# Second filter's tiles made between the token tiles of the first inverse transform, in buffers of their own, the first query projection ahead of that transform, and the last sums of bins on VectorE

## The chip, the cores and the metric

One core of a Trainium2 chip runs the whole program. TensorE (PE) multiplies matrices and writes PSUM, VectorE (DVE) and ScalarE (ACT) read PSUM and the on-chip memory SBUF, GpSimd (POOL) works on SBUF here, and SyncE (SP) issues the DMAs. Each engine runs its own list of instructions in order; semaphores tie the lists together. The metric is the device time of one execution in microseconds (us), as the median of several runs; the profile shows a single further execution.

## The reference, cut to what matters

The model has two layers. Each has a mixer with three branches (a long convolution called Hyena, a state space model, and windowed attention), gates and an output projection, and a feed-forward part. The change lies in the Hyena branch and in the projections beside it:

```
def long_conv(u, hf, hb, bias):
    k = jnp.concatenate([hf, jnp.zeros((1, C), F32), hb[:0:-1]], axis=0)
    spec = jnp.fft.rfft(uf, n=2 * L, axis=1) * jnp.fft.rfft(k, axis=0)[None]
    y = jnp.fft.irfft(spec, n=2 * L, axis=1)[:, :L]
    return (y + uf * bias.astype(F32)).astype(u.dtype)

def hyena_branch(hy_in, p):
    hc = dwconv(hy_in, p['hy_conv_w'], p['hy_conv_b'])
    v, x1, x2 = jnp.split(hc, 3, axis=-1)
    filt = hyena_filters(L, p)
    z = x1 * long_conv(v, filt[:, 0, 0], filt[:, 0, 1], p['hy_bias'][0])
    return x2 * long_conv(z, filt[:, 1, 0], filt[:, 1, 1], p['hy_bias'][1])
```

So there are two long convolutions, one after the other. Each needs the spectrum of its filter (two halves, forward and backward in time, 512 channels) and the spectrum of its input, their complex product, and an inverse transform. The filters come from a small network and an exponential decay, and do not depend on the tokens.

## The kernel before

The 128 prompt and 512 latent tokens are handled as 640 columns, or as five token tiles of 128. Layers run one after the other (`for l in range(DEPTH)`), and every engine's list is written out by hand. The transforms are matmuls with constant tables. PSUM is four slots of 1024 columns; `take` (L593) hands out the slot that was taken longest ago and makes PE wait until the reader of what lay in it, VectorE ("V") or ScalarE ("S"), is done; with `reuse` it takes the slot of a named tile instead.

The part around the change, in PE's order (L1241 to L1348), for each layer:

- Twelve tiles of the Hyena projection, `hy_project(0)` to `(11)`, 48 matmuls each (`dense_parts`, L669). Tiles 0 to 3 are v, 4 to 7 are x1, 8 to 11 are x2. ScalarE starts a short convolution over tokens of each (`conv_first`, L2132) and VectorE ends it in four instructions (`conv`, L1553 and L1556). Between tiles 7 and 8 stand the forward transforms: of the first filter (`edges` L1183/L1184, `filter_transform`, L1191) and of v (`transform`, L1191).
- The first inverse transform, five token tiles "z1" (L1267 to L1277). Tile 0, two matmuls of 512 columns, needs the product of the prompt's bins. Tiles 1 to 4, four matmuls each (L1273, L1275), need all products (`product_ready`). The first of them takes the PSUM slot of Hyena tile 8, the next the slots of tiles 9, 10 and 11.
- The second filter's five tiles (`filter_tile(1, c)`, L1170, two matmuls over 64 rows), with `q_projection(0)` behind the third; then `q_projection(1)`, in the PSUM slot of the first query tile, which ScalarE must have emptied (`q_kept(0)`, L2165).
- The forward transforms of the second filter and of the second input x1·z1 (`edges("K", 1, ..)` waits for the last filter tile), `q_projection(2)` and `(3)`, keys and values, then `product_ready(1)` and the second inverse transform "hyY" (L1324 to L1331), and the attention.

VectorE's list beside it: `spectrum(i)` (L1733) builds the input's bins, then makes four complex products per convolution, in two pairs a = 0 and 1. A product is four multiplications and two additions of 128 x 512 elements. Behind the second come the low half of Hyena's weight tile 11 (`tile_lo`, L588). After `spectrum(0)`: the convolutions of tiles 8 to 11, `tile_lo` of query tiles 0 and 1, five multiplications x1·z1 (L1812), five filter tiles (`filter_tile`, L1715 to L1727; the first two have two more instructions for the bias), `tile_lo` of query tiles 2 and 3, the split of the key and value weights (L549), `spectrum(1)`.

The sums and differences of the four products of each convolution are shared (L2413 to L2421, L1791 to L1793): GpSimd makes four for a = 0 and two for a = 1 (`op`, L2397), VectorE the other two (name "Y sums"). PE's `product_ready` waits for both. GpSimd also makes eight sums of filter bins per convolution earlier on.

ScalarE makes the decays of the second filter (`decays`, L2145, L2146) only once the last z1 tile is done, because `fsum` lies where the product's sums Yr are still being read; from the third tile on it waits for VectorE's tile two before, since `hb_tmp` has two buffers.

SP loads weights into two raw buffers, in the order of `blocks`; a load waits until the block two before it was used. Query block 1 waits for `tile_lo` of Hyena tile 11, the key and value block for that of query tile 1, the first gate block for that of query tile 3.

Of the kernel before, what the change touches and what calls it, by code (L numbers as in the profile page):

```python
# [5 lines left out]
ALU = mybir.AluOpType  # L6
# [250 lines left out]
def programs(nc, A, O, env):  # L257
# [74 lines left out]
    fsum = arena[:, 7680:10240].rearrange("p (c n) -> p c n", c=NT)  # L332
    fdif = arena[:, 10240:12800].rearrange("p (c n) -> p c n", c=NT)
    Yr, Ys = fsum, fdif
    Kr = arena[:, 12800:15360].rearrange("p (c n) -> p c n", c=NT)
    Ks = arena[:, 15360:17920].rearrange("p (c n) -> p c n", c=NT)
# [10 lines left out]
    hb_tmp = [arena[:, 14720:15232], arena[:, 15232:15744]]  # L347
# [9 lines left out]
    prod_a, prod_b = arena[:, 17920:18432], arena[:, 18432:18944]  # L357

# [14 lines left out]
    Y_parts = [((U_c, U_s), (T_c, T_s)), ((Kr[:, 1, :], Ks[:, 1, :]), (Kr[:, 2, :], Ks[:, 2, :]))]  # L373
# [605 lines left out]
    with nc.Block() as block:  # L979

        @block.tensor
        def _(pe):
# [48 lines left out]
            for l in range(DEPTH):  # L1031
# [142 lines left out]
                def q_projection(o):  # L1174

                    pe.wait_ge(vector_done, Vc["tile lo", "q", o])
                    s = take(pe, "S", "q", o, reuse=(l, "q", 0) if o == 1 else None)
                    Tn(dense_parts(pe, s, tile_parts("q", o), 0, h2).then_inc(tensor_done, 1), "q", o)
# [16 lines left out]
                def filter_transform(i):  # L1195

                    for kind, rhs in (("cos", fsum), ("sin", fdif)):
# [4 lines left out]
                    waved(s, 0, "cos", fsum, 0)  # L1202
                    Tn(waved(s, 512, "sin", fdif, 0).then_inc(tensor_done, 1), "K", i, "first")
                    s = take(pe, "S", "K", i, "rest")
                    waved(s, 0, "cos", fdif, 1, -3)
                    Tn(waved(s, 512, "sin", fsum, 1, -3).then_inc(tensor_done, 1), "K", i, "rest")
# [11 lines left out]
                def product_ready(i):  # L1218
                    pe.wait_ge(pool_done, Gp["Y", i, 1])
                    pe.wait_ge(vector_done, Vc["Y sums", i])  # L1220
# [30 lines left out]
                edges("K", 0, fsum, fdif, "S")  # L1251
# [5 lines left out]
                for o in range(8, 12):  # L1257
                    hy_project(o)

                for c in range(NT):  # L1260
# [4 lines left out]
                    s = take(pe, "V", "z1", c)  # L1265
                    if c == 0:
                        pe.matmul(slot(s)[:, 0:512], K("dft_c_p_t"), Yr[:, 0, :], start=True, stop=False)  # L1267
                        m = pe.matmul(slot(s)[:, 0:512], K("dft_s_p_t"), Ys[:, 0, :], start=False, stop=True)
                    else:
                        parity, j = (c - 1) % 2, (c - 1) // 2  # L1270
                        for a in range(2):
                            at = LH * a + P * j
                            pe.matmul(slot(s)[:, 0:512], K(INVERSE[parity][0], at, at + P), Yr[:, 1 + parity + 2 * a, :],  # L1273
# [1351 lines left out]
```

## Time and profile before

| | us |
|---|---|
| median of 3 runs (2614.25 to 2619.32) | 2614.75 |
| the profiled execution | 2623.04 |
| span of its core, first to last instruction | 2621.2 |
| PE busy in the span | 2530.2 |
| VectorE busy | 1225.5 |
| ScalarE busy | 832.1 |
| GpSimd busy | 231.7 |

How to read it: "busy" is the time in which an engine has an instruction under way. Matmuls are pipelined, so the start of one to the start of the next tells what it costs, and the printed duration is longer by the overlap. A matmul on 32-bit floats shows as two entries of its table or tile (x2). The idle time before an instruction is printed in square brackets with what ended it. Layer 0's part around the change runs from about 255 to 440 us after the start of the span, layer 1's from about 1543 to 1728 us, in the same order and nearly the same steps.

### The profile page before, as it was taken

To read this page: it belongs to the slowest core of one execution; us is meant where nothing else is said; L and a number is where in the kernel's file an instruction comes from. 1 tells how busy PE (TensorE), PEld (TensorE's weight loads), DVE (VectorE), ACT (ScalarE), POOL (GpSimd) and SP (SyncE) were. 2 spreads that over 40 slices of the span, in tenths; PEclk is the share of its full clock that TensorE was granted. 3 is DMA by queue.
4 is the path that set the end of the run, shared out by engine and by line. 5 is a ranking of instruction groups with operands and counts; after the bars stand their busy time and mean duration, and the time that the engine had idled before them with its cause. 6 is when DMAs were issued, how large, how long until landed. Compare 5 with 4: busy or idle time off the path is not lost. (4 is left out here: it accounts for less than half of the span.)

```text
span 2621.2 us, 39110 instructions
## 1 busy us (share of the span) xinstructions
PE 2530.2 (97%) x17091; PEld 2291.3 (87%) x17091; DVE 1225.5 (47%) x1829; ACT 832.1 (32%) x1232; POOL 231.7 (9%) x182
## 2 busy tenths in 40 slices
PE   6989999999999999999999998999999999999997
PEld 4948757899998999999988686769999989999997
DVE  3687778623234322323367777784222352222225
ACT  4433222612235322121364332244222362211122
POOL 0031311001111000000001303200011200000000
PEclk8999999999999999999999999999999999999999
DMA  7331111133433232323214221012332321222221
GB/s 253 105 109 66 42 35 67 39 112 109 121 98 96 80 101 93 101 93 101 81 46 140 70 85 35 19 67 64 114 121 81 113 65 65 84 70 89 65 81 41
DMA packets 215200, 223.88 MB, mean 85 GB/s; under 512 B 29544, under 2 KB 205104, under 8 KB 214134
## 3 DMA queue, kind: packets, MB, share of 16 engines
q1 hardware_dynamic: 215030, 221.38, 26.8%
q8 instruction: 135, 2.21, 0.4%
q14 instruction: 35, 0.29, 0.0%
HBM read 212.71 MB, written 8.65 MB: 84 GB/s over the span
## 5 line engine op out<-in xcount | busy, mean ns | idle before, releaser
L669 PE MATMUL ps<-arena_parts,weights_parts 128*128 128x320 f32 x8768 | 1513.9, 310 | 1.5 <-DVE arena L1556 1.5
L669 PEld LDWEIGHTS ps<-arena_parts,weights_parts 128*128 128x128 f32 x8768 | 1340.0, 188 | 25.5 <-DVE modulation L1454 6.6
L549 DVE TENSOR_TENSOR weights_parts<-weights,weights_parts 128x2048 fp32r<-128x2048 f32 (+2 forms) x134 | 272.0, 2030 | 763.6 <-ACT weights_parts L541 763.6
L669 PE MATMUL ps<-normed_parts,weights_parts 128*128 128x320 f32 x2528 | 575.5, 309 | 0.0
L669 PEld LDWEIGHTS ps<-normed_parts,weights_parts 128*128 128x128 f32 x2528 | 424.6, 188 | 0.0
L541 ACT CAST weights_parts<-weights 128x2048 fp32r<-128x2048 f32 (+2 forms) x134 | 224.3, 1674 | 253.0 <-PE ps L669 145.9
L640 PE MATMUL ps<-arena_parts,weights_parts 128*128 128x320 f32 x768 | 123.2, 315 | 1.9 <-DVE arena_parts L1959 1.9
L2445 POOL TENSOR_TENSOR normed<-normed 128x320 f32<-128x320 f32 (+1 forms) x24 | 28.9, 1203 | 1037.4 <-ACT normed L2348 973.2
L640 PEld LDWEIGHTS ps<-arena_parts,weights_parts 128*128 128x128 f32 x768 | 114.7, 188 | 6.4 <-DVE arena_parts L1959 2.9
L1972 DVE TENSOR_TENSOR act<-arena,ps 128x640 f32<-128x640 f32 x40 | 32.8, 821 | 175.0 <-PE ps L669 175.0
L652 PE MATMUL ps<-arena_parts 128*128 128x320 f32 x448 | 95.8, 320 | 13.7 <-DVE arena_parts L804 9.5
L2331 ACT CAST arena_parts<-act 128x640 fp32r<-128x640 f32 x44 | 31.8, 727 | 238.5 <-DVE act L1972 237.3
L2273 ACT ACTIVATE arena<-ps 128x640 f32<-128x640 f32 x48 | 33.8, 704 | 220.4 <-PE ps L669 220.4
L2438 POOL TENSOR_TENSOR arena<-arena 128x640 f32<-128x640 f32 x32 | 53.8, 1682 | 505.4 <-DVE arena L1923 496.4
L1733 DVE TENSOR_TENSOR arena<-arena 128x512 f32<-128x512 f32 x112 | 93.9, 879 | 1.3
L652 PEld LDWEIGHTS ps<-arena_parts 128*128 128x128 f32 x448 | 74.5, 192 | 17.3 <-DVE arena_parts L804 10.5
L2326 ACT ACTIVATE arena<-ps 128x640 f32<-128x640 f32 x40 | 28.2, 706 | 188.1 <-PE ps L669 187.9
L2390 POOL TENSOR_TENSOR arena<-const,arena 128x1024 f32<-128x1024 f32 x20 | 45.5, 2282 | 314.2 <-ACT weights L2087 252.6
L2179 ACT ACTIVATE arena<-arena 128x385 f32<-128x385 f32 (+2 forms) x80 | 48.7, 610 | 71.6 <-DVE arena L1857 71.3
L1191 PE MATMUL ps<-arena,residual 128*128 128x512 f32 x160 | 69.6, 592 | 0.0
L1991 DVE TENSOR_TENSOR arena<-arena,ps 128x640 f32<-128x640 f32 x32 | 26.3, 822 | 86.6 <-PE ps L669 86.6
L1191 PEld LDWEIGHTS ps<-arena,residual 128*128 128x128 f32 x160 | 30.3, 190 | 37.3 <-issue 35.9
(281 smaller groups left out, 2636.9 us busy)
## 6 DMA issues: line engine op xcount, KB each, us to landing
weights<-in_w_in_dram SPq DMA_DIRECT2D x48, 1024.0 KB, 5.4
weights<-in_ada_w_dram SPq DMA_DIRECT2D x40, 1024.0 KB, 6.5
weights<-in_ffn_w_gate_dram SPq DMA_DIRECT2D x22, 1024.0 KB, 5.4
weights<-in_ffn_w_up_dram SPq DMA_DIRECT2D x22, 1024.0 KB, 5.4
weights<-in_ffn_w_down_dram SPq DMA_DIRECT2D x24, 768.0 KB, 4.2
weights<-in_w_out_dram SPq DMA_DIRECT2D x8, 1024.0 KB, 5.0
residual_dram<-residual SPq DMA_DIRECT2D x2, 2560.0 KB, 12.0
residual<-residual_dram SPq DMA_DIRECT2D x2, 2560.0 KB, 9.4
```

The lines of the kernel that those rows point to most:

```text
L541: Sc(sc.copy(part_view(m, 0), raw_view(n)).then_inc(scalar_done, 1), "hi", m)
L549: Vc(dve.tensor_tensor(part_view(m, 1), raw_view(n), part_view(m, 0).bitcast(F32), ALU.subtract) .then_inc(vector_done, 1), "part", m)
L640: m = pe.matmul(dst, a[:, k, at:at + P], x[k][:, lo:hi], start=k == 0 and i == 0, stop=k == n - 1 and i == 2)
L652: m = pe.matmul(dst, a[:, k, at:at + P], x[k][:, lo:hi], start=k == 0 and i == 0, stop=k == KD - 1 and i == 2)
L669: m = pe.matmul(tokens(s)[0:cols, lo:hi], a[:, k, oc], x[k][:, lo:hi], start=k == 0 and i == 0, stop=k == n - 1 and i == 2)
L1191: m = pe.matmul(slot(s)[:, at:at + 512], K(kind + "_fwd", table, table + P), rhs[:, 1 + abs(r), :], start=r == residues[0], stop=r == resi ...
L1733: Vc(dve.tensor_tensor(out, a, b, how).then_inc(vector_done, 1), *name)
L1972: Vc(dve.tensor_tensor(act[f % 2], ffn_gate[f % 4], tokens(used("fup", f)), ALU.mult) .then_inc(vector_done, 1), "fup", f)
L2179: Sc(sc.activation(with_sink, with_sink, ACT.Exp, scale=-1.0, bias=stat[:, n, g:g + 1], accum_out=stat[:, n, 2 + g:3 + g]).then_inc(scalar ...
L2273: Sc(sc.activation(sig[g % 3], tokens(used("gate", oq, b, o)), ACT.Sigmoid) .then_inc(scalar_done, 1), "gate", oq, b, o)
L2390: Gp(pool.tensor_tensor(dA_tri[:, r, :].rearrange("p (h n) -> p h n", h=HEADS), tri, d, ALU.mult) .then_inc(pool_done, 1), "dA_tri", c, r)
L2438: Gp(pool.tensor_tensor(merged[:, m, :], merged[:, m, :], part[i % 2], ALU.add).then_inc(pool_done, 1), "added", i)
```

## The change

PE's list: `q_projection(0)` moves ahead of the first z1 tile, and takes the oldest slot (that of Hyena tile 8); z1 tile 0 then has the slot of tile 9; z1 tile 1 takes the slot of the query tile (`reuse`); `q_projection(1)` takes the oldest slot. The filter tiles 0 to 3 of the second filter stand one by one between the z1 tiles 1 to 4, the fifth behind the last. `product_ready` waits for VectorE alone.

VectorE's list: all four sums of each pair are made here, right after the pair's products; GpSimd's six per convolution are dropped. Into the last part of `spectrum(0)` move the convolutions of Hyena tiles 8 and 9 and `tile_lo` of query tile 0. The multiplications x1·z1 and the filter tiles alternate. ScalarE empties query tile 0 before the decays, and starts the decays when the products of the first convolution are done, not the last z1 tile; it starts `tile_hi` of query tile 1 at the sums of the first pair.

Buffers: the second filter's sum and difference lie where the first filter's spectrum lay, and the other way round (`area`); its backward half lies in `prod_a` and `prod_b`. No DMA is added or moved in SP's list.

```diff
-    fsum = arena[:, 7680:10240].rearrange("p (c n) -> p c n", c=NT)
-    fdif = arena[:, 10240:12800].rearrange("p (c n) -> p c n", c=NT)
+    area = [arena[:, a:a + 2560].rearrange("p (c n) -> p c n", c=NT) for a in (7680, 10240, 12800, 15360)]
+    fsum, fdif = (area[0], area[2]), (area[1], area[3])
     Yr, Ys = fsum, fdif
+    Kr, Ks = (area[2], area[0]), (area[3], area[1])
+    hb_tmp = [[arena[:, 14720:15232], arena[:, 15232:15744]], [prod_a, prod_b]]
...
# PE
-                    s = take(pe, "S", "q", o, reuse=(l, "q", 0) if o == 1 else None)
+                    s = take(pe, "S", "q", o)
...
-                    pe.wait_ge(pool_done, Gp["Y", i, 1])
-                    pe.wait_ge(vector_done, Vc["Y sums", i])
+                    pe.wait_ge(vector_done, Vc["Y", i, 1])
...
+                q_projection(0)
+
+                def input_tokens(c):
...
-                    s = take(pe, "V", "z1", c)
+                    s = take(pe, "V", "z1", c, reuse=(l, "q", 0) if c == 1 else None)
...
-                for c in range(NT):
-                    filter_tile(1, c)
-                    if c == 2:
-                        q_projection(0)
+                input_tokens(0)
+                for c in range(1, NT):
+                    input_tokens(c)
+                    filter_tile(1, c - 1)
+                filter_tile(1, NT - 1)
                 q_projection(1)
                 pe.wait_ge(vector_done, Vc["fsum", 1, 4])
...
# VectorE, end of spectrum(i)
-                        for n, (yr, ys) in enumerate(Y_parts[a]):
-                            g = 1 + 2 * a + n
-                            complex_product(yr, ys, Yr[:, g, :], Ys[:, g, :], Kr[:, g, :], Ks[:, g, :], "Y", i, a)
-                            if (i, a, n) == (0, 0, 1):
-                                tile_lo(dve, l, "hy", 11)
-                    (_, ys), (_, ys_mirror) = Y_parts[1]
-                    op(Ys[:, 4, :], ys, ys_mirror, ALU.add)
-                    op(Ys[:, 3, :], ys, ys_mirror, ALU.subtract, "Y sums", i)
+                        (yr, ys), (yr_mirror, ys_mirror) = Y_parts[i][a]
+                        g = 1 + 2 * a
+                        complex_product(yr, ys, Yr[i][:, g, :], Ys[i][:, g, :], Kr[i][:, g, :], Ks[i][:, g, :])
+                        if (i, a) == (0, 1):
+                            conv("hy", 9, x2T[:, 1, :], ("conv4", "hy", 9))
+                        g += 1
+                        complex_product(yr_mirror, ys_mirror, Yr[i][:, g, :], Ys[i][:, g, :], Kr[i][:, g, :], Ks[i][:, g, :])
+                        if (i, a) == (0, 0):
+                            tile_lo(dve, l, "hy", 11)
+                        op(Yr[i][:, g - 1, :], yr, yr_mirror, ALU.add)
+                        op(Yr[i][:, g, :], yr, yr_mirror, ALU.subtract)
+                        op(Ys[i][:, g, :], ys, ys_mirror, ALU.add)
+                        op(Ys[i][:, g - 1, :], ys, ys_mirror, ALU.subtract, "Y", i, a)
+                        if (i, a) == (0, 0):
+                            conv("hy", 8, x2T[:, 0, :], ("conv4", "hy", 8))
+                            tile_lo(dve, l, "q", 0)
...
-                for o in range(4):
-                    conv("hy", 8 + o, x2T[:, o, :], ("conv4", "hy", 8 + o))
-                for o in range(2):
-                    tile_lo(dve, l, "q", o)
-                for c in range(NT):
+                def input_tokens(c):
                     dve.wait_ge(tensor_done, Tn["z1", c])
...
-                for c in range(NT):
-                    filter_tile(1, c)
+                conv("hy", 10, x2T[:, 2, :], ("conv4", "hy", 10))
+                input_tokens(0)
+                conv("hy", 11, x2T[:, 3, :], ("conv4", "hy", 11))
+                for c in range(1, NT):
+                    input_tokens(c)
+                    filter_tile(1, c - 1)
+                    if c == 2:
+                        tile_lo(dve, l, "q", 1)
+                filter_tile(1, NT - 1)
...
-                dve.wait_ge(pool_done, Gp["Y", 1, 1])
+                dve.wait_ge(vector_done, Vc["Y", 1, 1])
                 for o in range(4):
                     rope(o)
...
# ScalarE
-                sc.wait_ge(pool_done, Gp["Y", 0, 0])
+                sc.wait_ge(vector_done, Vc["Y", 0, 0])
                 tile_hi(sc, l, "q", 1)
                 conv_first(11)
-                sc.wait_ge(tensor_done, Tn["z1", NT - 1])
+                q_kept(0)
+                sc.wait_ge(vector_done, Vc["Y", 0, 1])
                 for c in range(NT):
                     decays(1, c)
-                q_kept(0)
...
# GpSimd
-                    for a in range(2):
-                        (yr, ys), (yr_mirror, ys_mirror) = Y_parts[a]
-                        g = 1 + 2 * a
-                        pool.wait_ge(vector_done, Vc["Y", i, a])
-                        op(Yr[:, g, :], yr, yr_mirror, ALU.add)
-                        if a == 0:
-                            op(Ys[:, g + 1, :], ys, ys_mirror, ALU.add)
-                            op(Ys[:, g, :], ys, ys_mirror, ALU.subtract)
-                        op(Yr[:, g + 1, :], yr, yr_mirror, ALU.subtract, "Y", i, a)
```

The lines that begin with # name the engine of what follows. Elsewhere `fsum`, `fdif`, `Yr`, `Ys`, `Kr`, `Ks`, `Y_parts` and `hb_tmp` get the index i of the convolution.

## Rows read from the trace of the kernel before

**Rows 1.** Page, busy time, share of span and instructions of TensorE.

```profile
PE 2530.2 (97%) x17091; PEld 2291.3 (87%) x17091; DVE 1225.5 (47%) x1829; ACT 832.1 (32%) x1232; POOL 231.7 (9%) x182
```

**Rows 2.** Waits of PE: line, what ended it, us in total, times, longest.

```profile
PE ps L1267 <- DVE arena L1556: 14.0, 2, 7.0
...
PE ps L669 <- ACT act L2165: 4.3, 2, 2.2
...
PE ps L1324 <- POOL arena L2397: 3.5, 2, 1.8
```

**Rows 3.** Timeline of PE, layer 0: start, us, line, count, [idle before].

```profile
255.38 1.13 PE L1170 MATMUL ps<-weights 64*128 64x512 f32 x4
...
314.87 0.46 PE L669 MATMUL ps<-arena_parts,act_parts 128*128 128x320 f32 x2
...
321.08 0.45 PE L669 MATMUL ps<-arena_parts,act_parts 128*128 128x320 f32 x2
328.52 2.05 PE L1267 MATMUL ps<-arena,const 128*128 128x512 f32 x2 [6.99 <-DVE arena L1556]
...
333.66 1.02 PE L1273 MATMUL ps<-arena,residual 128*128 128x512 f32 x2
334.52 1.02 PE L1275 MATMUL ps<-arena,residual 128*128 128x512 f32 x2
...
367.09 1.02 PE L1183 MATMUL ps<-arena,const 128*128 128x512 f32 x2
```

**Rows 4.** Timeline of PE, layer 1, the same places.

```profile
1608.78 0.45 PE L669 MATMUL ps<-arena_parts,act_parts 128*128 128x320 f32 x2
...
1657.59 1.02 PE L1183 MATMUL ps<-arena,const 128*128 128x512 f32 x2
```

**Rows 5.** Windows: stretch, busy us of PE, PEld, DVE, ACT, POOL, granted clock.

```profile
1649.00:1657.50 8.50, 8.50 (x48) 8.50 (x49) 5.31 (x7) 1.66 (x2) 0.00 (x0) 0.80 0.23 64
...
1728.00:1760.00 32.00, 28.83 (x230) 18.46 (x229) 26.37 (x95) 21.28 (x61) 2.30 (x13) 0.89 0.38 136
```

**Rows 6.** Timeline of VectorE, layer 0, from the second product to the filter tiles.

```profile
306.48 3.83 DVE L1733 TENSOR_TENSOR arena<-arena 128x512 f32<-128x512 f32 x6
...
311.48 14.46 DVE L1733 TENSOR_TENSOR arena<-arena 128x512 f32<-128x512 f32 x14
...
328.51 0.35 DVE L1553 SCALAR_TENSOR_TENSOR arena<-ps,param_cols,arena 128x127 f32<-128x127 f32 x1
...
335.60 1.21 DVE L588 TENSOR_TENSOR weights_parts<-weights,weights_parts 128x1024 fp32r<-128x1024 f32 x1
...
337.87 1.87 DVE L1812 TENSOR_TENSOR arena<-arena,ps 128x512 f32<-128x512 f32 x3
...
347.31 0.69 DVE L1715 TENSOR_TENSOR arena<-arena,ps 128x512 f32<-128x512 f32 x1 [0.75 <-ACT arena L2146]
...
355.13 0.68 DVE L1715 TENSOR_TENSOR arena<-arena,ps 128x512 f32<-128x512 f32 x1
...
357.78 0.68 DVE L1715 TENSOR_TENSOR arena<-arena,ps 128x512 f32<-128x512 f32 x1
```

**Rows 7.** Timeline of GpSimd, layer 0, its sums of products; VectorE between them.

```profile
310.38 7.42 POOL L2397 TENSOR_TENSOR arena<-residual,arena 128x512 f32<-128x512 f32 x4 [15.13 <-DVE arena L1733]
323.62 3.44 POOL L2397 TENSOR_TENSOR arena<-arena 128x512 f32<-128x512 f32 x2 [5.82 <-DVE arena L1733]
...
318.39 5.15 DVE L1733 TENSOR_TENSOR arena<-arena 128x512 f32<-128x512 f32 x8
```

**Rows 8.** Timeline of ScalarE, layer 0: the first query tile emptied.

```profile
359.13 0.67 ACT L2165 COPY act<-ps 128x640 f32<-128x640 f32 x1
```

**Rows 9.** Page, DMA issues: count, KB each, median us to landing.

```profile
weights<-in_w_in_dram SPq DMA_DIRECT2D x48, 1024.0 KB, 5.4
```

**Rows 10.** Timelines around the second inverse, layer 0: VectorE, then PE.

```profile
399.34 18.22 DVE L1733 TENSOR_TENSOR arena<-arena 128x512 f32<-128x512 f32 x20
...
418.73 0.49 PE L1324 MATMUL ps<-const,arena 128*128 128x128 f32 x2 [1.76 <-POOL arena L2397]
```

## What the change should do to the time

> **What bounds the kernel now.** Read the page's busy times first: TensorE (PE) is busy 2530.2 of 2621.2 us [rows 1], so only what PE waits for, or does slowly, can be won. Read PE's waits next: three lie around the change, twice each, once a layer [rows 2]. 7.0 us before the first inverse's first tile, ended by VectorE's convolution; 2.2 us before the second query projection, ended by ScalarE's copy of the first; 1.8 us before the second inverse, ended by GpSimd's sums. Then PE's timeline tells what a stage takes. A Hyena tile spends 6.21 us from the first to the last of its 8 groups (314.87 to 321.08), 0.89 a group, 7.1 us a tile; the last tile leaves PE free at 321.37, the last group's start and a third of a group. Then PE waits to 328.52, and the second filter's transform starts at 367.09: 45.7 us [rows 3]. In layer 1 the stage goes from 1609.08 (likewise) to 1657.59: 48.5 us [rows 4]. The excess of 2.8 us is clock: over the 8.5 us of the second query projection there the granted clock is 0.80 on average, so part of it ran at 1.2 GHz and not at 2.4, after the wait of 2.2 us [rows 2, 5]. Layer 0 has slow matmuls too: 328.52 to 333.66 holds four entries that cost 0.86 each at full speed (333.66 to 334.52), 3.4 us, and took 5.1 [rows 3]. So the slow clock costs 1.7 us in layer 0 and 1.7 + 2.8 in layer 1, 6 us in all.
>
> Why is VectorE late for PE? Its timeline has six instructions of a product in 3.83 us, 0.64 each with their waits, then fourteen in 14.46 [rows 6]. GpSimd's timeline explains it: while GpSimd makes four sums (310.38 to 317.80), VectorE takes from 311.48 to 318.39 for four instructions, 1.73 each; the next eight, with GpSimd idle, take 5.15 us, 0.64 each; then GpSimd makes two more sums and the last two of VectorE are slow again [rows 6, 7]. The two hold each other up; fourteen at 0.64 would be 9.0, so it costs 5.5 us, and the convolutions start only at 326. One costs 2.36 (three from 328.51 to 335.60) [rows 6].
>
> **The change, part by part, for layer 0.** PE's own work stays the same, in another order. VectorE first, since PE waits on it. At 311.48 it has two products and a weight half behind it, as before, since no step ahead of that is touched. Now come: four sums, 4 x 0.64 = 2.6; a convolution 2.4; the low half of query tile 0, 1.13 (two from 335.60 to 337.87); a product 3.8; a convolution 2.4; a product 3.8; four sums 2.6 [rows 6, 7]. Sum 18.7: all sums ready at 330.2. Six instructions are added, 3.8 us; GpSimd's silence gives 5.5 back.
>
> PE: the query projection, 7.1 us, stands where the 7.0 us wait was, to 328.4; its slot was freed by the convolution at 316.4, its weights were ready at 317.6. The first z1 tile, two matmuls at 0.86, ends at 330.15. It waits for nothing: the convolution of tile 9 ends at 323.8. The second z1 tile needs the sums of 330.2, and a signal of some 0.1 us (PE's start at 328.52 comes 0.01 after that of the next convolution, which waits for the same one [rows 3, 6]); and it needs the query tile copied by ScalarE, 0.67 us [rows 8], done by 329.3. In ScalarE's queue ahead of that copy stand a weight half, which now waits for the sums of 314, and a convolution start, both long done. I take no wait, 0.3 at most.
>
> From there tiles alternate. Four matmuls of 0.86 are 3.43; a filter tile between other shapes costs 1.06 (an estimate, under its printed 1.13) [rows 3]. VectorE's list: convolution to 332.5, z1 multiplication 0.62 to 333.1, convolution to 335.4, multiplication to 336.0, filter tile with bias 3.91 (two from 347.31 to 355.13) to 339.9 [rows 6]. PE ends z1 tile 1 at 333.6 and filter tile 0 at 334.65; z1 tile 2 needs the slot of Hyena tile 11, which that second convolution frees: start 335.55, a new wait of 0.9. After it PE: z1 to 339.0, filter 340.1, z1 343.5, filter 344.6, z1 348.0, two filters 350.0, query projection 357.15. VectorE: multiplication 340.5, filter tile 344.4, low half of query tile 1 345.5, multiplication 346.1, filter tile of 2.65 (355.13 to 357.78) 348.8, multiplication 349.4, filters 352.0 and 354.7 [rows 6]. Slots are free in time: the fourth filter tile's at about 342 for 348. PE's transform waits for the last filter tile, 354.7 against 357.15: 2.4 us to spare. ScalarE's decays start at 330.2, run ahead of the tiles that use them, and hide there; started behind the inverse they would stop VectorE at its first filter tile. SP's key and value load follows the low half of query tile 1, 345.5 and not 338; it is wanted at about 358, 12 us for a load that lands in 5.4 [rows 9]. No other DMA is passed.
>
> So 321.37 to 357.15, 35.8 us, against 45.7 and 48.5: 9.9 won in layer 0, 12.7 in layer 1 (same schedule, at full clock, since both long waits are gone). These 22.6 us are 18.3 of waits [rows 2] and 6 of slow matmuls, less 1.8 for the new waits.
>
> Second inverse: PE reaches it at 418.73 - 1.76 = 416.97. VectorE has from 399.34 three products and eight sums: 3 x 3.83 + 8 x 0.64 = 16.6, to 415.9, in place of 18.22 and GpSimd's tail [rows 10]. PE no longer waits: 1.76 a layer, 3.5. Behind it the inverse is PE's own work, and VectorE's split of gate weights comes sooner than before. From there all moves up as a block.
>
> Sum: 22.6 + 3.5 = 26.1. The profiled execution takes 2623.04, so 2596.9 for it; the median of the runs is 8.3 lower, for which no row gives a cause, and becomes 2614.75 - 26.1 = **2588.6**.
>
> Bounds of what the trace doesn't show. If the timed runs have none of the slow matmuls, the gain is 26 - 6 = 20: 2594.7. An interleaved filter tile could cost 0.9 or, with changes of shape doubled, 1.5: 1 us better to 4 worse over both layers. If the tight places at 330.2 and 335.5 slip by 0.5 us each, 2 us. I take 1.06, nearest to the row, and the profiled clock. The case's own range is 2585 to 2598.
>
> **Rivals.** *The slow VectorE is not GpSimd's doing.* Then the 5.5 us stay: sums at 335.7, PE waits 5.5 at the second z1 tile and runs slow behind it, 1.7. Layer 0 wins 9.9 - 5.5 - 1.7 = 2.7, layer 1 5.5, the second inverse nothing: 2605 to 2608. Against it: the eight quick ones exactly between GpSimd's two stretches [rows 7]. Chance 0.04.
>
> *VectorE ends last.* The 2.4 us to spare are all there is against hand-overs in both directions. If each of ten costs 0.5 more, 2.6 us a layer are lost, 2594; at 1 us each, 2604. A signal costs 0.1 [rows 3, 6], so it takes a queue behind a waiting instruction. The same comes out if the query tile's copy is not ready, as the change says it is, when PE wants that slot. Chance 0.08.
>
> *The clock falls in the alternating stretch: the slow side.* There PE changes shape and slot every 1 to 3.4 us and meets a semaphore each time. A pair printed as 1.02 us is 2.05 at the low level [rows 3]. The stretch holds 20.8 us of PE work a layer; at 1.2 GHz throughout it costs 41.6 more for both, against 26.1 won: 2630. It decides from 13 us of slowed work a layer. For it: attention in layer 1, with short waits and small tiles, is granted 0.89 over 32 us, and the second query projection there 0.80 [rows 5]. Against it: in the stretch as forecast PE waits once, 0.9 us. At attention's 0.89 it costs 2.6 us a layer, 2594, inside my range. Chance of slower 0.05.
>
> The Trainium skill, "TensorE: Matmul & The Clock Gate", section "A second HAM failure mode: psum-queue depth-cycling", speaks for this rival: it tells of a kernel in which PE, going round PSUM banks, idled briefly between groups and its clock went to and fro between the two levels. The trace bears it out for attention alone; by that rule the time would be 2594 to 2630.
>
> *Nothing won, within 0.2%*: a late load or a later wait takes back over 20 us. No row shows one. Chance 0.03.
>
> **How the numbers follow.** Forecast 0.80 at 2588.6. The range reaches to the mild forms of the second and third rivals: 2582 to 2600. Within 0.2% (5.2 us, about what a measurement of this kernel can tell from no change) lie 0.03 and a little of the rivals: 0.04. Slower 0.05, faster 0.91.
>
> **What would show it.** Right: the query projection directly behind the last Hyena tile, and no wait of 7 us; VectorE's products at 3.8 us each up to the sums; under 1.5 us of PE wait between the z1 tiles; 35 to 37 us from the last Hyena tile to the second filter's transform in both layers, granted 1.00; no wait before the second inverse. Wrong: VectorE's pairs still at 1.7 us an instruction; a wait of the transform for the last filter tile; a granted clock under 0.9 between the z1 tiles; a wait of the key and value split for its load.

## The result, and the profile after

The changed kernel takes 2591.05 us (median of 4 runs, 2587.51 to 2593.82) against 2617.03 of the kernel before on the same chip (4 runs, 2614.25 to 2622.05): a ratio of 0.9901, 95% interval 0.9883 to 0.9918. That is 26.0 us less, where the prediction's sum had 26.1; the forecast of 2588.6 was counted from the 2614.75 shown before. The profiled execution takes 2590.26 us, its span is 2588.4.

The page of the changed kernel, busy time by engine, answers to [rows 1]:

```profile
PE 2517.3 (97%) x17091; PEld 2283.8 (88%) x17091; DVE 1214.8 (47%) x1853; ACT 832.5 (32%) x1232; POOL 187.1 (7%) x158
```

GpSimd (POOL) has 24 instructions fewer, six for each of two convolutions in two layers, and VectorE 24 more; yet VectorE is busy 10.7 us less, 1214.8 against 1225.5.

PE's timeline of the changed kernel, layer 0: start, us, line, count, idle before. It answers to [rows 3].

```profile
268.11 1.02 PE L1182 MATMUL ps<-arena,const 128*128 128x512 f32 x2
...
317.62 0.46 PE L668 MATMUL ps<-arena_parts,weights_parts 128*128 128x320 f32 x2
...
324.69 1.02 PE L1267 MATMUL ps<-arena,const 128*128 128x512 f32 x2
...
326.40 1.02 PE L1273 MATMUL ps<-arena,residual 128*128 128x512 f32 x2
...
329.93 1.13 PE L1169 MATMUL ps<-weights 64*128 64x512 f32 x4
331.76 1.13 PE L1273 MATMUL ps<-arena,residual 128*128 128x512 f32 x2 [0.71 <-DVE arena L1558]
...
335.39 1.13 PE L1169 MATMUL ps<-weights 64*128 64x512 f32 x4
336.45 1.13 PE L1273 MATMUL ps<-arena,residual 128*128 128x512 f32 x2
337.42 1.02 PE L1275 MATMUL ps<-arena,residual 128*128 128x512 f32 x2
338.27 1.02 PE L1273 MATMUL ps<-arena,residual 128*128 128x512 f32 x2
339.13 1.02 PE L1275 MATMUL ps<-arena,residual 128*128 128x512 f32 x2
340.08 1.13 PE L1169 MATMUL ps<-weights 64*128 64x512 f32 x4
...
344.77 1.99 PE L1169 MATMUL ps<-weights 64*128 64x512 f32 x8
346.69 0.56 PE L668 MATMUL ps<-arena_parts,residual_parts 128*128 128x320 f32 x2
...
353.85 1.02 PE L1182 MATMUL ps<-arena,const 128*128 128x512 f32 x2
...
403.57 0.38 PE L1326 MATMUL ps<-const,arena 128*128 128x128 f32 x2
```

The last Hyena tile ends at 317.62 and the query projection (L668) follows without a gap to 324.69. The first two z1 tiles (324.69, 326.40) wait for nothing; the third waits 0.71 us. The filter tiles (L1169) stand between the z1 tiles, and the second filter's transform starts at 353.85: 36.23 us after the last Hyena tile. The second inverse (403.57) has no idle time ahead of it.

VectorE's timeline of the changed kernel, layer 0, answers to [rows 6 and 7]; the last two lines lie ahead of the second inverse, as in [rows 10]:

```profile
307.73 2.49 DVE L1735 TENSOR_TENSOR arena<-residual,arena 128x512 f32<-128x512 f32 x4
...
313.71 3.82 DVE L1735 TENSOR_TENSOR arena<-arena 128x512 f32<-128x512 f32 x6
...
319.88 6.35 DVE L1735 TENSOR_TENSOR arena<-arena 128x512 f32<-128x512 f32 x10
326.37 0.35 DVE L1555 SCALAR_TENSOR_TENSOR arena<-ps,param_cols,arena 128x127 f32<-128x127 f32 x1
...
328.59 0.68 DVE L1819 TENSOR_TENSOR arena<-arena,ps 128x512 f32<-128x512 f32 x1
...
350.65 0.69 DVE L1729 TENSOR_TENSOR arena<-arena 128x512 f32<-128x512 f32 x1
...
392.38 10.22 DVE L1735 TENSOR_TENSOR arena<-arena 128x512 f32<-128x512 f32 x16
402.51 2.29 DVE L548 TENSOR_TENSOR weights_parts<-weights,weights_parts 128x2048 fp32r<-128x2048 f32 x1
```

Every group of products and sums has 0.62 to 0.64 us an instruction; none of [rows 6]'s slow ones is left. The first convolution's sums end at 319.88 + 6.35 = 326.23, and PE's second z1 tile starts at 326.40. The last filter tile ends at 351.34, 2.5 us before PE wants it.

**Where the time went.** Two stages of a layer are touched: A, from the first filter's transform to the second's, and B, from there to the second inverse. Their bounds are starts on PE's timeline. For the changed kernel they stand above: A 353.85 - 268.11 = 85.74, B 403.57 - 353.85 = 49.72. For the kernel before, A needs two starts that were not shown:

```profile
271.86 1.02 PE L1183 MATMUL ps<-arena,const 128*128 128x512 f32 x2
...
1559.57 0.59 PE L1183 MATMUL ps<-arena,const 128*128 128x512 f32 x1
```

With [rows 3, 4, 10]: A 367.09 - 271.86 = 95.23 in layer 0 and 1657.59 - 1559.57 = 98.02 in layer 1, B 418.73 - 367.09 = 51.64 in both. The table has these stages for all kernels of this study, read in the same way from the one profiled execution of each, the sum of A and B over both layers, and the median time less that sum ("rest"). Each ratio is to runs of the kernel before on the same chip (medians 2616.46 to 2618.26), so it can differ a little from the quotient of two rows.

| kernel | median, us | ratio to before, 95% interval | A, layer 0 / 1 | B, layer 0 / 1 | A + B | rest |
|---|---|---|---|---|---|---|
| before | 2617.03 | | 95.23 / 98.02 | 51.64 / 51.64 | 296.5 | 2320.5 |
| changed | 2591.05 | 0.9883 to 0.9918 | 85.74 / 85.74 | 49.72 / 49.71 | 270.9 | 2320.1 |
| changed, again (e8) | 2592.67 | 0.9888 to 0.9917 | 85.73 / 85.74 | 49.71 / 49.71 | 270.9 | 2321.8 |
| before, sums on VectorE (e1) | 2610.82 | 0.9967 to 0.9986 | 93.93 / 93.97 | 49.72 / 49.71 | 287.3 | 2323.5 |
| changed, sums on GpSimd (e2) | 2598.55 | 0.9914 to 0.9944 | 85.96 / 85.95 | 51.63 / 51.64 | 275.2 | 2323.4 |
| changed, filter tiles behind (e3) | 2597.31 | 0.9910 to 0.9944 | 89.19 / 89.19 | 49.82 / 49.82 | 278.0 | 2319.3 |
| changed, query behind (e4) | 2610.17 | 0.9952 to 0.9981 | 94.19 / 94.66 | 49.71 / 49.71 | 288.3 | 2321.9 |
| changed, GpSimd multiplies (e5) | 2618.46 | 1.0002 to 1.0020 | 91.07 / 91.10 | 55.37 / 55.37 | 292.9 | 2325.6 |
| changed, GpSimd writes (e6) | 2592.11 | 0.9888 to 0.9915 | 85.74 / 85.74 | 49.71 / 49.72 | 270.9 | 2321.2 |
| changed, tile 11 first (e7) | 2593.80 | 0.9900 to 0.9927 | 85.14 / 85.14 | 49.71 / 49.71 | 269.7 | 2324.1 |
| the same, again (e9) | 2592.99 | 0.9883 to 0.9919 | 85.13 / 85.13 | 49.71 / 49.71 | 269.7 | 2323.3 |

A + B falls by 25.6 us, and the median by 26.0: the gain lies in the two touched stages. Where the clock does not fall in them, they come out alike to 0.02 us between layers and between executions (changed, e6, e8; e7, e9). The rest, in which no kernel here moves an instruction, goes from 2319.3 to 2325.6, by 6 us.

Why the rest moves, two executions of the same kernel show. Windows of the 36 us behind the second inverse in layer 0, first the changed kernel, then its other execution (e8); the number ahead of the last two is the granted clock:

```profile
404.00:440.00 36.00, 32.44 (x202) 23.50 (x201) 28.37 (x83) 12.24 (x42) 1.55 (x9) 1.00 0.34 122
```

```profile
404.00:440.00 36.00, 33.34 (x185) 23.94 (x185) 27.57 (x80) 10.93 (x39) 1.55 (x9) 0.91 0.34 122
```

The same part of the program was granted 1.00 once and 0.91 once. The spans of these two executions are 2588.4 and 2592.5, with A + B the same, 270.9 us. So the spans of before and changed, 32.8 us apart, are 25.6 of the touched stages and 7.2 of the rest. Of these, 3.75 lie ahead of A in layer 0 (271.86 against 268.11), where the change has moved nothing. The clock granted in the first 135 us differs, 0.91 before and 0.95 changed; how much of the 7.2 the clock makes is not worked out.

### The profile page after: what moved, and what is told of

It is laid out like the page before. It is cut to its first block, busy times and chain, and to the rows that moved or that the text cites. A ratio compares the mean times of both kernels' runs of the same rounds, so it can differ in the third digit from the quotient of the medians.

```text
span 2588.4 us, 39112 instructions
## 1 busy us (share of the span) xinstructions
PE 2517.3 (97%) x17091; PEld 2283.8 (88%) x17091; DVE 1214.8 (47%) x1853; ACT 832.5 (32%) x1232; POOL 187.1 (7%) x158
## 4 chain that ended last, share of the span: by engine, by line
PE 87%; DVE 6%; ACT 2%; DMA 1%; issue 1%; SPq 1%; POOL 0%; DVEq 0%; ACTq 0%
PE ps L668 65%; PE ps L651 4%; PE ps L639 3%; PE ps L1190 3%; PE ps L718 2%; DVE arena L1735 1%; PE ps L909 1%; PE ps L1367 1%; PE ps L1095 1%; DVE arena L1872 1%; PE ps L1169 1%; DMA weights<-in_w_in_dram 1%; PE ps L1145 1%; PE ps L1333 1%; PE ps L1332 1%
## 5 line engine op out<-in xcount | busy, mean ns | idle before, releaser
L668 PE MATMUL ps<-arena_parts,weights_parts 128*128 128x320 f32 x8768 | 1513.0, 310 | 1.5 <-DVE arena L1558 1.5
L668 PEld LDWEIGHTS ps<-arena_parts,weights_parts 128*128 128x128 f32 x8768 | 1339.5, 188 | 24.0 <-DVE modulation L1456 6.6
L668 PE MATMUL ps<-normed_parts,weights_parts 128*128 128x320 f32 x2528 | 575.5, 309 | 0.0
L668 PEld LDWEIGHTS ps<-normed_parts,weights_parts 128*128 128x128 f32 x2528 | 424.6, 188 | 0.0
L1735 DVE TENSOR_TENSOR arena<-arena 128x512 f32<-128x512 f32 x120 | 77.1, 687 | 1.2
```

What stands on the lines that cost most here:

```text
L668: m = pe.matmul(tokens(s)[0:cols, lo:hi], a[:, k, oc], x[k][:, lo:hi], start=k == 0 and i == 0, stop=k == n - 1 and i == 2)
L1735: Vc(dve.tensor_tensor(out, a, b, how).then_inc(vector_done, 1), *name)
```

## The experiments

The theory: PE waits for VectorE in these stages. VectorE is late, for one thing because GpSimd's sums slow it; the projection gives PE work for the time that is left, and the alternating order lets VectorE start on the filter tiles early. Each of these three parts can be undone by itself. The moved convolutions, ScalarE's earlier start and the buffers are not: what they bring alone is not measured. The main rival: VectorE's 1.70 us operations are not GpSimd's doing.

**e1, the sums alone.** The kernel before, with GpSimd's sums made by VectorE.

```diff
-                    pe.wait_ge(pool_done, Gp["Y", i, 1])
-                    pe.wait_ge(vector_done, Vc["Y sums", i])
+                    pe.wait_ge(vector_done, Vc["Y", i, 1])
...
+                        op(Yr[:, g - 1, :], yr, yr_mirror, ALU.add)
+                        op(Yr[:, g, :], yr, yr_mirror, ALU.subtract)
+                        op(Ys[:, g, :], ys, ys_mirror, ALU.add)
+                        op(Ys[:, g - 1, :], ys, ys_mirror, ALU.subtract, "Y", i, a)
...
-                        pool.wait_ge(vector_done, Vc["Y", i, a])
-                        op(Yr[:, g, :], yr, yr_mirror, ALU.add)
...
-                        op(Yr[:, g + 1, :], yr, yr_mirror, ALU.subtract, "Y", i, a)
...
```

> The kernel before with one part of the change: all eight sums of bins of each convolution on VectorE, none on GpSimd; order of the tiles, buffers and projection as before. My theory (GpSimd's sums slow VectorE's from 0.60 to 1.70 us each): 32 operations of 0.63 us in place of 26 of which five took 1.70, so convolution 8 is done about 1.5 us earlier and TensorE's wait ahead of the first inverse goes from 7.0 to about 5.5 us; the wait ahead of the second inverse (1.76 us) goes. Together 3.2 us a layer, 6.5 us in all: about 2610 us against 2617 of the kernel before, down to 2607 if the clock falls less. Rival (VectorE's long operations have nothing to do with GpSimd): six more operations of 1.70 us a convolution on VectorE, about 10 us later in place of 1.5 earlier, 2640 or more.

Measured: 2610.82 us against 2618.26 of the kernel before beside it, ratio 0.9976. VectorE's timeline of e1, from the first sums to the first convolution, then PE's wait for that convolution:

```profile
309.51 2.49 DVE L1732 TENSOR_TENSOR arena<-residual,arena 128x512 f32<-128x512 f32 x4
311.92 10.22 DVE L1732 TENSOR_TENSOR arena<-arena 128x512 f32<-128x512 f32 x16
322.27 0.35 DVE L1552 SCALAR_TENSOR_TENSOR arena<-ps,param_cols,arena 128x127 f32<-128x127 f32 x1
```

```profile
324.73 2.04 PE L1266 MATMUL ps<-arena,const 128*128 128x512 f32 x2 [5.16 <-DVE arena L1555]
```

All twenty take 0.62 to 0.64 us each. PE's two waits of 7.0 us are 5.2 each (10.3 in all), 1.8 less, and the wait ahead of the second inverse is gone. B falls by 1.92 a layer, A by 1.30 in layer 0 and by 4.05 in layer 1. What A has beside the 1.8 is clock: in layer 0 the slow stretch behind the wait costs 0.5 us more than before, in layer 1 it costs 0.7 less, and the second query projection, slow there before, runs at full clock, 1.5 less. So the rival falls: more operations on VectorE made it quicker.

**e2, the sums undone.** The changed kernel, with six of eight sums of each convolution on GpSimd.

```diff
+                    pe.wait_ge(pool_done, Gp["Y", i, 1])
                     pe.wait_ge(vector_done, Vc["Y", i, 1])
...
-                        op(Yr[i][:, g - 1, :], yr, yr_mirror, ALU.add)
-                        op(Yr[i][:, g, :], yr, yr_mirror, ALU.subtract)
-                        op(Ys[i][:, g, :], ys, ys_mirror, ALU.add)
-                        op(Ys[i][:, g - 1, :], ys, ys_mirror, ALU.subtract, "Y", i, a)
+                        if a:
+                            op(Ys[i][:, g, :], ys, ys_mirror, ALU.add)
+                            op(Ys[i][:, g - 1, :], ys, ys_mirror, ALU.subtract, "Y", i, 1)
...
```

What is left out puts the other six on GpSimd, and lets the engines that need them wait for it.

> The changed kernel with one part undone: six of the eight sums of bins of each convolution back on GpSimd, as in the kernel before; order of the tiles, buffers and projection stay changed. My theory: in the first convolution the sums are ready 2 to 3 us later, and since VectorE has them now only 0.2 us ahead of TensorE, all of that is a wait ahead of the second token tile; the 1.8 us wait ahead of the second inverse is back. About 4 to 5 us a layer, 8 to 10 us in all over the changed kernel (2591): 2599 to 2601 us. Rival (the sums' engine is indifferent once the order is changed): 2591.

Measured: 2598.55 us, 0.9929; 7.5 us over the changed kernel, under the expected 8 to 10, and A + B only 4.3 over it. The second inverse waits its 1.76 again. But the second z1 tile waits 0.71 us, not 2 to 3, and A grows by 0.22 a layer: the third tile's wait of 0.71 is gone in exchange. The sums are ready at 327.23, 1.0 us later than in the changed kernel (326.23). GpSimd's timeline of e2, then VectorE's beside it:

```profile
306.64 6.07 POOL L2413 TENSOR_TENSOR arena<-residual,arena 128x512 f32<-128x512 f32 x4 [15.13 <-DVE arena L1736]
323.78 3.45 POOL L2413 TENSOR_TENSOR arena<-arena 128x512 f32<-128x512 f32 x2 [11.07 <-DVE arena L1736]
```

```profile
307.96 0.35 DVE L1556 SCALAR_TENSOR_TENSOR arena<-ps,param_cols,arena 128x127 f32<-128x127 f32 x1
...
308.73 0.75 DVE L1556 SCALAR_TENSOR_TENSOR arena<-ps,param_cols,arena 128x511 f32<-128x511 f32 x1
309.51 0.75 DVE L1559 SCALAR_TENSOR_TENSOR arena<-ps,param_cols,arena 128x511 f32<-128x511 f32 x1
```

GpSimd's first four sums (306.64 to 312.71) now stand beside the convolution of tile 8, which reads PSUM (ps) and takes its usual 0.35 and 0.75 us. What slows VectorE is thus not GpSimd's work as such: it depends on what VectorE reads. In the changed order stage A, with the first convolution, gains only 0.2 us a layer from having its sums on VectorE; B, where only operations on SBUF stand beside the second convolution's sums, gains 1.92.

**e3, the alternation undone.** The changed kernel, with the second filter's tiles behind the z1 tiles on both engines.

```diff
                 for c in range(1, NT):
                     input_tokens(c)
-                    filter_tile(1, c - 1)
-                filter_tile(1, NT - 1)
+                for c in range(NT):
+                    filter_tile(1, c)
...
```

The same is done in VectorE's list.

> The changed kernel with the second filter's tiles all behind the first inverse's token tiles, on TensorE and on VectorE, in place of one between two; sums, buffers and the projection stay changed. My theory: TensorE has the token tiles done some 5 us earlier and then the filter tiles, but VectorE needs about 2.1 us for each filter tile and starts on the first only behind the last token tile, so the next transform waits some 3 us for VectorE's last filter tile: 3 us a layer, 6 us over the changed kernel, 2597 us. Rival (the order of the tiles on TensorE does nothing, since the same matmuls run): 2591.

Measured: 2597.31 us, 0.9927, 6.3 over the changed kernel; A is 3.45 longer in each layer. PE's timeline of e3, layer 0:

```profile
340.79 4.56 PE L1169 MATMUL ps<-weights 64*128 64x512 f32 x20
347.30 0.54 PE L668 MATMUL ps<-arena_parts,residual_parts 128*128 128x320 f32 x2 [1.95 <-DVE arena L1718]
...
349.18 0.73 PE L668 MATMUL ps<-arena_parts,weights_parts 128*128 128x320 f32 x2
...
357.86 1.12 PE L1182 MATMUL ps<-arena,const 128*128 128x512 f32 x2 [1.72 <-DVE arena L1729]
```

The five filter tiles follow one another in 4.56 us, less than in the changed kernel. Then PE waits 1.95 us for a slot that a filter tile on VectorE frees, and 1.72 us for VectorE's last one: two waits in place of the one that I had named, 3.7 us in all. Behind the first of them part of the query projection runs at 1.2 GHz (pairs print 0.73 in place of 0.46), and it takes 8.8 us in place of 7.2. In exchange the z1 and filter tiles themselves take 1.2 us less than alternating, and the 0.71 us wait is gone. So the 3.45 is near the expected 3 because terms that were not in the theory cancel.

**e4, the projection undone.** The changed kernel, with the first query projection behind the third filter tile.

```diff
-                q_projection(0)
-
                 def input_tokens(c):
...
                     filter_tile(1, c - 1)
+                    if c == 3:
+                        q_projection(0)
...
```

The slots follow, and ScalarE empties the query tile behind the decays again.

> The changed kernel with the first query projection back behind the third filter tile, so that it does not stand between the last Hyena tile and the first token tile; sums, buffers and the order of filter and token tiles stay changed. My theory: the 7.1 us of the projection covered the time until VectorE's sums; without it TensorE waits some 7 us between the first and the second token tile, the clock falls for a while behind it (1.7 us), and the projection costs its 7.1 us later: 7 to 9 us a layer, 14 to 18 us over the changed kernel, 2605 to 2609 us. Rival (TensorE would have had other time to spare in the stage for the projection): under 2596.

Measured: 2610.17 us, 0.9967, 19.1 over the changed kernel and so 1.1 above the expected 14 to 18; A is 8.45 and 8.92 longer, 17.4 in all. PE's timeline of e4, layer 0:

```profile
319.31 1.02 PE L1267 MATMUL ps<-arena,const 128*128 128x512 f32 x2
327.12 2.08 PE L1272 MATMUL ps<-arena,residual 128*128 128x512 f32 x2 [6.79 <-DVE arena L1736]
328.99 1.91 PE L1274 MATMUL ps<-arena,residual 128*128 128x512 f32 x2
330.69 1.42 PE L1272 MATMUL ps<-arena,residual 128*128 128x512 f32 x2
```

The wait of 6.79 us stands where the projection stood, and behind it the pairs of matmuls print 2.08 and 1.91 us in place of 1.02: 1.2 in place of 2.4 GHz, as behind the 6.99 us wait of [rows 3]. Of the three parts this one costs most when undone.

**e5, reads added on GpSimd.** The changed kernel, with six multiplications of two constants on GpSimd in each convolution, whose result nobody uses.

```diff
+                    pool.wait_ge(vector_done, Vc["product", i, 0])
+                    for n in range(6):
+                        op(lnvar_buf[:, 0:512], K("cos"), K("sin"), ALU.mult)
+                        pool.wait_ge(pool_done, Gp.count)
...
```

> The changed kernel with work added that nobody uses: in each convolution six multiplications of 128x512 on GpSimd, which read two constants in SBUF and write a spare area, released when VectorE has its second product of the first half. My theory (the two engines slow each other when both read SBUF): while the six run, VectorE's operations on SBUF take 1.70 in place of 0.60 us; four to six of them fall there, so the sums are ready 4.3 to 6.6 us later, and TensorE waits 4 to 6.5 us ahead of the second token tile and 3 to 5.5 us ahead of the second inverse: 7 to 12 us a layer, 14 to 24 us over the changed kernel (2591), 2605 to 2615 us. Rival (VectorE's 1.70 us came from its own operations or their operands): 2591.

Measured: 2618.46 us, 1.0011: the whole gain is gone, and 3.5 us more than I expected. GpSimd's timeline of e5, then VectorE's beside it, then PE's two waits:

```profile
306.90 10.51 POOL L2414 TENSOR_TENSOR lnvar<-const 128x512 f32<-128x512 f32 x6 [15.12 <-DVE arena L1735]
```

```profile
308.00 6.87 DVE L1735 TENSOR_TENSOR arena<-residual,arena 128x512 f32<-128x512 f32 x4
315.00 0.35 DVE L1555 SCALAR_TENSOR_TENSOR arena<-ps,param_cols,arena 128x127 f32<-128x127 f32 x1
...
318.42 3.81 DVE L1735 TENSOR_TENSOR arena<-arena 128x512 f32<-128x512 f32 x6
```

```profile
330.98 1.95 PE L1273 MATMUL ps<-arena,residual 128*128 128x512 f32 x2 [3.39 <-DVE arena L1735]
...
414.83 0.80 PE L1326 MATMUL ps<-const,arena 128*128 128x128 f32 x2 [5.49 <-DVE arena L1735]
```

The four sums take 6.87 us in place of 2.49, 1.72 each. The convolution of tile 8 takes its usual 0.35 and 0.75 beside GpSimd's last two multiplications (the six end at 317.41), and the next product, with GpSimd idle, 0.64 an instruction. PE then waits 3.4 us ahead of the second z1 tile (4 to 6.5 expected) and 5.5 ahead of the second inverse. A + B grows by 22.0, inside the expected 14 to 24; the rest grows by 5.5, which I had not counted. The clock granted in the 36 us behind the second inverse of layer 1 was 0.83:

```profile
1701.00:1737.00 36.00, 33.60 (x161) 24.42 (x161) 25.65 (x70) 8.68 (x32) 1.18 (x7) 0.83 0.34 121
```

The same stretch of the changed kernel has 0.91. Whether the wait ahead of the inverse brings this about, or chance as between the two executions above, these runs don't tell.

**e6, writes added on GpSimd.** As e5, with memsets of the same area in place of the multiplications.

```diff
-                        op(lnvar_buf[:, 0:512], K("cos"), K("sin"), ALU.mult)
+                        Gp(pool.memset(lnvar_buf[:, 0:512], 0.0).then_inc(pool_done, 1))
```

> As the kernel with six multiplications added on GpSimd, but with six memsets that only write the same spare area. If what slows VectorE is GpSimd's reading of SBUF: 2591 us, no wait ahead of the second token tile, VectorE's operations 0.60 us. If any work of GpSimd on SBUF slows VectorE: as with the multiplications, 2605 to 2615 us for as long as the memsets run. The Trainium skill (SBUF - State Buffer, Who interferes with whom) says that a GpSimd instruction that only writes does not contend with VectorE's with two inputs in SBUF, which is the first of the two.

Measured: 2592.11 us, 0.9902, and A + B as in the changed kernel. GpSimd's timeline of e6, then VectorE's beside it:

```profile
306.43 3.46 POOL L2432 MEMSET lnvar<- 128x512 f32 x6 [15.11 <-DVE arena L1735]
```

```profile
307.55 2.49 DVE L1735 TENSOR_TENSOR arena<-residual,arena 128x512 f32<-128x512 f32 x4
```

From 307.55 to 309.89 the sums run beside memsets, and they take the same 2.49 us as with GpSimd idle. So it is GpSimd's reading of SBUF, and not its writing, that slows a VectorE instruction with two operands in SBUF. The Trainium skill ("SBUF — State Buffer", section "Who interferes with whom") says the same: such an instruction contends with a GpSimd instruction that reads SBUF and not with one that only writes it; e2, e5 and e6 agree.

**e7 and e9, the last wait.** The changed kernel, with VectorE's convolution of Hyena tile 11 ahead of the first z1 multiplication; e8 is the changed kernel once more, beside e9.

```diff
-                input_tokens(0)
                 conv("hy", 11, x2T[:, 3, :], ("conv4", "hy", 11))
+                input_tokens(0)
```

> The changed kernel with one change of order on VectorE: the convolution of Hyena tile 11 ahead of the first token tile's multiplication. My theory: the third token tile waits 0.7 us for its slot, which tile 11's convolution frees; the convolution then ends 0.8 us earlier and that wait is gone in both layers: 1.2 to 1.4 us less than the changed kernel, 2589.7 us, to be seen in the trace and at the edge of what the times can tell. Rival (the first multiplication is then 2.4 us later, and the fourth or a later token tile waits for its slot in place of the third): 2591.

Measured: 2593.80 us, 0.9913, though A is 0.60 shorter in both layers, 1.2 us in all, as expected. The loss of 2.7 us was against the theory, so both were run again:

> The changed kernel itself once more, beside the kernel with tile 11's convolution first on the same chip. If the 2.7 us by which that one was slower, though its trace shows the two touched stages 1.2 us shorter, lie in the kernel: this one 2591 and the other 2593 to 2594 us. If they were chance: both within 1.5 us of each other, with the changed kernel the slower by 1.2.

> The kernel with the convolution of Hyena tile 11 ahead of the first token tile's multiplication once more. If its loss lies in the kernel (a longer stretch at half clock behind the second inverse, as the trace showed at 427 and 1703 us): 2593 to 2594 us, and the same two stretches. If chance: 2590 us.

Measured: e8 2592.67 and e9 2592.99 us on the same chip. A is again shorter by 0.60 in both layers, and the times are the same within what they can tell. That meets the 1.5 us named for chance, but the changed kernel was not the slower of the two. The stretch behind the second inverse of layer 1 in e9:

```profile
1680.00:1716.00 36.00, 34.13 (x177) 24.14 (x177) 26.82 (x77) 10.29 (x37) 1.42 (x9) 0.86 0.34 121
```

It has 0.86, as in e7, against 0.91 in both executions of the changed kernel; in layer 0 e7, e8 and e9 have 0.91. This is the sign that was named for a loss in the kernel. So these runs leave open whether the order lengthens that stretch or chance did; e1 has 0.86 there too, with another order. The 1.2 us are real in the trace and too small beside the rest, 2320 to 2324 in these four. No version here beats the changed kernel by more than can be measured.

## Why the prediction was right

**The mechanism.** The step that the prediction rested on, that GpSimd's sums hold VectorE up, is shown by e1 (VectorE has more to do and is done earlier) and e5 (with reads on GpSimd the 1.7 us instructions are back). Each of the three parts of the change is needed: undone alone they cost, in A + B, 4.3 (sums), 7.1 (alternation) and 17.4 us (projection). That is 28.8, 3.2 more than the change brings as a whole; so the costs do not simply add, and those of e3 and e4 hold slow clock as well.

**Its terms.** Against the prediction's list for layer 0, moved by the 3.75 us by which the changed kernel's last Hyena tile ends earlier (321.37 and 317.62):

| step | predicted | measured |
|---|---|---|
| sums of the first convolution ready | 326.45 | 326.23 |
| first filter tile on PE | 329.85 | 329.93 |
| wait at the third z1 tile | 0.9 | 0.71 |
| filter tile to filter tile on PE | 4.49 | 4.69 |
| VectorE's last filter tile done | 350.95 | 351.34 |
| second filter's transform | 353.40 | 353.85 |
| A shorter, layer 0 / 1 | 9.9 / 12.7 | 9.5 / 12.3 |
| B shorter, each layer | 1.76 | 1.92 |

The term that was most mis-sized is the alternating cycle: 340.08 - 335.39 = 4.69 us, not 3.43 + 1.06 = 4.49. The filter tile itself does take 1.06 (335.39 to 336.45); 0.2 us a cycle come from the z1 matmuls, of which the first pair behind a filter tile takes 0.97 in place of 0.86 and the last 0.95. The price of a change of shape thus fell on both neighbours here, and only the filter tile's share was counted. B gained 0.16 more than the wait; 0.11 of it is the first matmul behind the wait, 0.33 us from its start to the next in the kernel before (1709.23 to 1709.56 in layer 1) and 0.22 now (403.57 to 403.79). In sum A came 0.8 us short over both layers and B 0.3 over: 25.6 for 26.1. That the medians fell by 26.0 is closer than they can tell, with a rest that moves by 6 us; so near a hit is partly luck.

**The rivals.** The slow VectorE without GpSimd is ruled out by e1 and e5. VectorE did not end last: 2.5 us to spare, 2.4 predicted. The clock did not fall in the alternating stretch. Windows of the changed kernel, the stage in layer 0 and its alternating part in layer 1, granted clock ahead of the last two numbers:

```profile
317.00:354.00 37.00, 36.29 (x159) 22.91 (x158) 35.03 (x55) 10.15 (x14) 0.00 (x0) 1.00 0.11 33
1597.00:1627.00 30.00, 29.30 (x111) 15.93 (x110) 28.32 (x44) 9.26 (x13) 0.00 (x0) 1.00 0.13 40
```

Both were granted 1.00, 2.4 GHz throughout, with one wait of 0.7 us in each; in e4, with a wait of 6.8 us there, the clock fell. Changing shape and slot every few microseconds did not lower the clock here.

**The clock's share.** The prediction took 6 us of the gain from slow matmuls and left open whether the timed runs have them. The medians fall by 26.0, and without those 6 it would have been 20. The interval of the ratio gives 21.5 to 30.6, and beside e8 21.7 to 29.3. That speaks for slow matmuls in the timed runs, but does not show them: the rest moves by 6 us, and of the other executions only the mean clock of the whole span is on record (0.990 to 0.994 in the four of the changed kernel), which does not tell where it fell.

One reading was off. The prediction put layer 1's excess of 2.8 us to the second query projection, behind its wait of 2.2 us. Only 1.5 lie there (1648.91 to 1657.59, against 359.95 to 367.09 in layer 0); 1.3 lie in the first inverse, whose slow stretch lasted longer than in layer 0. And the same wait in layer 0 of the kernel before was followed by full clock, where [rows 5] has 0.80 for layer 1:

```profile
359.00:367.00 8.00, 7.05 (x48) 7.08 (x49) 6.29 (x9) 2.70 (x4) 0.00 (x0) 1.00 0.06 11
```

In e1 the wait is there too, and both layers have 1.00 behind it. So these 2.8 us are what one profiled execution had, and need not be in every run.

**What it did not see.** It counted GpSimd's silence as 5.5 us for VectorE in the first convolution, which is right for the order before. For the changed order e2 shows that leaving GpSimd its sums would cost A only 0.2 us a layer: the convolution moved in beside the first four reads PSUM, so the sums are 1.0 us late and not 5.5, and most of that takes the place of the wait at the third z1 tile. The sum came out right all the same, because both edits are in the change.

## What to carry to other kernels

When an engine's instructions of one kind suddenly take almost three times as long, put the other engines' timelines beside it and look for a second engine reading the same memory: here moving six instructions onto the late engine made it earlier. A wait of the bound engine can be filled with work that is ready by then: undoing the move of that one projection cost more (17.4 us) than undoing each of the other two, added up (11.4). Price a change by stages between landmarks, which repeat to 0.02 us where the clock does not fall in them, and not by whole spans, which differed by 4 us between two executions of the same kernel.

## What the runs showed of the hardware

- VectorE and GpSimd take turns when both have SBUF operands to read: in e5 one instruction of each starts every 1.70 us, against 0.60 us for VectorE alone and 1.25 us for GpSimd beside the convolution in e2. So each of GpSimd's instructions cost VectorE 1.1 us, less than it takes by itself.
- VectorE's convolutions, which have one of their operands in PSUM, are not slowed by GpSimd's reads: 0.35 and 0.75 us beside them in e2 and e5, as without.
- A wait of 0.7 us on PE was not followed by a lower clock; waits of 6.8 (e4), 5.2 (e1), 3.4 (e5) and 1.95 us (e3) were, in both layers. Behind the wait of 2.2 us the clock fell once (layer 1 of the kernel before) and stayed at 1.00 three times (its layer 0, both layers of e1): the length of the wait alone did not decide it.
